# An SSM block and a gated attention block in one launch: turns placed between products, one output unit earlier, weights of the norms loaded earlier

**Profiler page.** How to read it: one execution, slowest core, us unless ns; L and a number is a source line. 1 busy time by engine, 2 the same in 40 slices (tenths; PEclk the granted TensorE clock), 3 DMA queues, 4 the chain that set the end, 5 groups by cost and what they waited for, 6 DMA issues and landing times.

```text
span 2176.6 us, 27590 instructions
## 1 busy us (share of the span) xinstructions
PE 2125.7 (98%) x9966; PEld 1691.3 (78%) x9966; DVE 1281.4 (59%) x2112; ACT 777.9 (36%) x1025; POOL 86.0 (4%) x130
## 2 busy tenths in 40 slices
PE   7999999999999999999999999989999999998999
PEld 5887877778787777777778888868877778776787
DVE  5567767677676767777852323252227777666333
ACT  5232424233242422424342212252224445664211
POOL 0000000000000000000000000000001012010000
PEclk9999999999999999999999999989999999999999
DMA  6555655455555555555463423343332332112332
GB/s 215 164 158 157 183 153 170 147 160 169 164 159 163 169 152 164 164 166 163 158 223 125 155 96 127 126 137 93 90 97 76 93 85 63 61 59 68 126 116 96
DMA packets 213857, 294.44 MB, mean 135 GB/s; under 512 B 16075, under 2 KB 150115, under 8 KB 212643
## 3 DMA queue, kind: packets, MB, share of 16 engines
q1 hardware_dynamic: 200722, 256.12, 38.0%
q0 software_dynamic: 8624, 29.04, 4.9%
q10 hardware_dynamic: 4448, 8.45, 1.1%
HBM read 273.51 MB, written 20.05 MB: 135 GB/s over the span
## 4 chain that ended last, share of the span: by engine, by line
PE 93%; DVE 3%; ACT 2%; issue 1%; DMA 1%; ACTq 0%; POOL 0%; DVEq 0%; SPq 0%; POOLq 0%
PE ps L2260 28%; PE ps L2262 28%; PE ps L2261 28%; PE ps L2348 2%; PE ps L2352 1%; PE ps L2588 1%; PE ps L2611 1%; PE ps L2500 1%; PE ps L2330 1%; PE ps L2592 1%; PE ps L2602 0%; PE ps L2425 0%; PE ps L2332 0%; DMA vrows<-in_kv_a_norm_dram 0%; DVE w_lo L1670 0%
## 5 line engine op out<-in xcount | busy, mean ns | idle before, releaser
L2260 PE MATMUL ps<-hn_hi,w_hi 128*128 128x512 f32 x1280 | 517.8, 405 | 0.8 <-DVE hn_lo L1429 0.8
L2261 PE MATMUL ps<-hn_lo,w_hi 128*128 128x512 f32 x1280 | 505.7, 395 | 0.0
L2262 PE MATMUL ps<-hn_hi,w_lo 128*128 128x512 f32 x1280 | 505.6, 395 | 0.0
L1670 DVE TENSOR_TENSOR w_lo<-w_raw,w_hi 128x1024 fp32r<-128x1024 f32 x174 | 213.3, 1228 | 428.6 <-ACT w_hi L1052 426.7
L1052 ACT ACTIVATE w_hi<-w_raw 128x1024 fp32r<-128x1024 f32 x174 | 183.6, 1059 | 486.4 <-PE ps L2262 444.8
L1419 DVE TENSOR_TENSOR w_lo<-w_raw,w_hi 128x1024 fp32r<-128x1024 f32 x162 | 198.0, 1222 | 227.9 <-ACT w_hi L925 227.2
L925 ACT ACTIVATE w_hi<-w_raw 128x1024 fp32r<-128x1024 f32 x162 | 171.0, 1057 | 433.1 <-PE ps L2262 419.3
L2260 PEld LDWEIGHTS ps<-hn_hi,w_hi 128*128 128x128 f32 x1280 | 240.2, 188 | 63.1 <-issue 3.8
L2261 PEld LDWEIGHTS ps<-hn_lo,w_hi 128*128 128x128 f32 x1280 | 240.2, 188 | 60.7 <-issue 5.0
L2262 PEld LDWEIGHTS ps<-hn_hi,w_lo 128*128 128x128 f32 x1280 | 240.0, 187 | 58.7
L2260 PE MATMUL ps<-w_hi,y_hi 128*128 128x512 f32 x512 | 204.7, 400 | 7.5 <-DVE y_lo L1679 7.5
(11 more groups left out here) (368 smaller groups left out, 2662.3 us busy)
## 6 DMA issues: line engine op xcount, KB each, us to landing
ada_raw<-in_w_ada_dram SPq DMA_DIRECT2D x128, 384.0 KB, 3.3
w_raw<-in_ssm_w_in_dram SPq DMA_DIRECT2D x96, 512.0 KB, 4.5
w_raw<-in_ssm_w_in_dram SPq DMA_DIRECT2D x128, 256.0 KB, 4.1
w_raw<-in_w_in_dram SPq DMA_DIRECT2D x64, 512.0 KB, 3.9
w_raw<-in_ssm_w_out_dram SPq DMA_DIRECT2D x60, 512.0 KB, 3.7
csb<-cs_rows POOLq DMA_DIRECT2D x32, 512.0 KB, 7.1
w_raw<-in_w_out_dram SPq DMA_DIRECT2D x32, 512.0 KB, 4.2
y_rows<-yt POOLq DMA_DIRECT2D x8, 1024.0 KB, 4.7
```

The lines of the kernel that those rows point to most:

```text
L1670: nc.vector.tensor_tensor(w_lo[:, slot, :], w_raw[:, slot, :], w_hi[:, slot, :].bitcast(F32), ALU.subtract).then_inc(lo_ready, 1)
L2260: nc.tensor.matmul(out_, a_hi, b_hi, start=start, stop=False)
L2261: nc.tensor.matmul(out_, a_hi, b_lo, start=False, stop=False)
L2262: return nc.tensor.matmul(out_, a_lo, b_hi, start=False, stop=stop)
```

**Timings so far.**

| | before |
|---|---|
| median of 3 runs | 2178.76 us |
| the profiled execution's own time | 2178.15 us |
| its span | 2176.6 us |
| TensorE (PE) busy | 2125.7 us, 98% |
| VectorE (DVE) busy | 1281.4 us, 59% |
| ScalarE (ACT) busy | 777.9 us, 36% |
| GpSimd (POOL) busy | 86.0 us, 4% |
| share of TensorE in the chain that ended last | 93% |
| granted TensorE clock, mean of the span | 0.992 |

**Reference program.**

```python
hn = rmsnorm(x, ln_g)
proj = hn @ ssm_w_in                    # 2048 -> 4096 (z) + 6144 (x, B, C) + 64 (dt)
xbc = silu(causal_conv(proj[xbc]))      # 4 taps
y = ssd_chunked_scan(xs * dt, dt * a, B, C) + d_skip * xs     # 8 groups, 64 heads of 64
y = rmsnorm(y * silu(z), norm_g)
x1 = rmsnorm(x + y @ ssm_w_out, final_g)                      # 4096 -> 2048

shift, scale, gate = split(silu(c) @ w_ada + b_ada)
h = rms_norm(x1) * (1 + scale) + shift
xr, gr, qc, kvc, kr, ga = split(h @ w_in)                     # 2048 -> 4160
y_rnn = rg_lru(conv(xr)) * silu(gr)
q, kv = rms_norm(qc) @ w_uq, rms_norm(kvc) @ w_ukv            # 8 heads, 128 + 64 / 128 + 128
q_nope, k_nope, q_pe, k_pe = rms-normed with gains, rope on the last two
y_att = causal_softmax(q @ k / sqrt(192)) @ v * silu(ga)
out = x1 + gate * (concat(y_rnn, y_att) @ w_out)
```

**Patch.**

- Beginning: TensorE first turns the identity 30 times, then turns each tile of x once it is normed, with 14, 14, 7 and 8 more turns of the identity behind the tiles; the weight row's turn comes behind the second tile. The first weight unit's load stands right behind the loads of x. ScalarE takes each root right behind its square, and VectorE leaves the last two quarters of the last tile for later. Blocks 5 to 7 are turned between the products of the first unit, which wait for one block at a time.
- Last scan: a ninth output unit stands behind the last chunk's sum (step 13), and y_hi(0) and y_lo(0) stand ahead of the gate z.
- Middle: four blocks are turned ahead of the first product; each later block is turned behind the products of the block four before it. ScalarE modulates block kb + 1 ahead of h_hi of block kb; VectorE scales the second quarter of all tiles ahead of the first h_lo and makes the second ada columns later. Eight identity turns stand in the second ada piece and twelve behind it.
- Attention: the gains of the q and k norms are loaded before the recurrence, into other tiles (cols and x1_part in place of ysq and a tile of their own); the first pair's root comes ahead of its q copies. In the last pair the turns of the probabilities take banks 7 and 6 in turn in place of 6 alone, qpe goes to bank 5, one of its output tiles moves ahead of its first score, and the y2 blocks are made in another order.
- Some tiles (tri, prep, csb) change places in SBUF; the tiles' sizes stay.

The core of the diff:

```diff
...
-LAST_SCAN = (1, 2, 4, 5, 7, 8, 10, 11)
+LAST_SCAN = (1, 2, 4, 5, 7, 8, 10, 11, 13)
...
+def qpe_bank(g):
+    return 5 if g == PAIRS - 1 else 2
...
-    return 6 if p == PAIRS - 1 else 5 + j % 2
+    return 7 - j % 2 if p == PAIRS - 1 else 5 + j % 2
...
         sp.dma_start(xt[:, t, :], x[0, t * P:(t + 1) * P, :]).then_inc(x_landed[t], 16)
+    for h in range(2):
+        at = 2 * D_INNER + h * GROUPS * P
+        sp.dma_start(unit_ap(w_raw, 0)[:, :, h * P:(h + 1) * P], w_in_rows[:, 0:UKT, at:at + P]
+                     ).then_inc(raw_landed[0], 16)
     sp.wait_ge(rows_zeroed, 1)
...
+    for k, gain in enumerate((q_norm_nope_2, k_norm_nope_2)):
+        pool.dma_start(gain_c[:, k:k + 1], gain[0].rearrange("(c o) -> c o", o=1)).then_inc(gains_landed, 16)
+    for at, gain in ((gain_q, q_norm_rope_2), (gain_k, k_norm_rope_2)):
+        pool.dma_start(at, gain[0].partition_broadcast(P)).then_inc(gains_landed, 16)
     with pool.Fori(0, RNN_BLOCKS) as j:
...
     pool.wait_ge(rnn_done, RNN_BLOCKS)
-    for k, gain in enumerate((q_norm_nope_2, k_norm_nope_2)):
-        pool.dma_start(gain_c[:, k:k + 1], gain[0].rearrange("(c o) -> c o", o=1)).then_inc(gains_landed, 16)
-    for k, gain in enumerate((q_norm_rope_2, k_norm_rope_2)):
-        pool.dma_start(gain_b[:, k * ROPE:(k + 1) * ROPE], gain[0].partition_broadcast(P)
-                       ).then_inc(gains_landed, 16)
     st.done(nc.gpsimd.memset(maskn[:], 0.0))
...
                              ).then_inc(xss_ready, 1)
-        if t:
-            x_std(t - 1)
-    x_std(NT - 1)
+        x_std(t)
...
             if prev and u == 0:
+                if not cur:
+                    y_hi(0)
                 z_tanh(gp, 1)
...
                 j = LAST_SCAN.index(u)
-                y_hi(j)
+                if j:
+                    y_hi(j)
                 out1_hi(0, j + AHEAD)
...
     act.wait_ge(yt_ready, GROUPS * NQ)
-    for j in range(Y_HALF // 2, Y_HALF):
+    for j in range(len(LAST_SCAN), Y_HALF):
         if j == Y_HALF // 2 + 1:
...
     act.wait_ge(ada_cols_ready, 2)
-    for kb in range(KB + 1):
-        if kb < KB:
-            act.wait_ge(h_turned, kb + 1)
-            if kb >= 4:
-                act.wait_ge(h_lo_ready, kb - 3)
-            nc.scalar.activation(h_mod[:, kb % 4, :], ps[:, 4 + kb % 4, :], ACT.Identity,
-                                 bias=shc[:, kb:kb + 1], scale=scc[:, kb:kb + 1]).then_inc(h_mod_ready, 1)
-        if kb:
-            act.wait_ge(h_mod_ready, kb)
-            nc.scalar.activation(h_hi[:, kb - 1, :], h_mod[:, (kb - 1) % 4, :], ACT.Copy
-                                 ).then_inc(h_hi_ready, 1)
-        if kb in (UKT, 2 * UKT):
-            u = kb // UKT + 1
+    def modulate(kb):
+        act.wait_ge(h_turned, kb + 1)
+        if kb >= 4:
+            act.wait_ge(h_lo_ready, kb - 3)
+        nc.scalar.activation(h_mod[:, kb % 4, :], ps[:, 4 + kb % 4, :], ACT.Identity,
+                             bias=shc[:, kb:kb + 1], scale=scc[:, kb:kb + 1]).then_inc(h_mod_ready, 1)
+    def make_h_hi(kb):
+        act.wait_ge(h_mod_ready, kb + 1)
+        nc.scalar.activation(h_hi[:, kb, :], h_mod[:, kb % 4, :], ACT.Copy).then_inc(h_hi_ready, 1)
+    modulate(0)
+    make_h_hi(0)
+    modulate(1)
+    for kb in range(1, KB):
+        if kb + 1 < KB:
+            modulate(kb + 1)
+        make_h_hi(kb)
+        if kb in (3, 7):
+            u = (kb + 1) // UKT + 1
             split_hi(U_RNN + u, u, landed_before(U_RNN) + 1)
...
+        def norm_root():
+            act.wait_ge(root_asked, g + 4)
+            nc.scalar.activation(nrm[:], nrm[:], ACT.Sqrt).then_inc(root_done, 1)
+        if g == 0:
+            norm_root()
         act.wait_ge(q_turned, g + 1)
...
             read_tile(g + 1, 0)
-        act.wait_ge(root_asked, g + 4)
-        nc.scalar.activation(nrm[:], nrm[:], ACT.Sqrt).then_inc(root_done, 1)
+        if g:
+            norm_root()
         if g + 1 < PAIRS:
...
             if g + 1 == PAIRS and k in (4, 5):
-                make_y2_hi(k - 4)
-            if not cur and k < 6:
-                for b in range(2 * k + 2, 2 * k + 4):
+                for b in range(2 * k - 8, 2 * k - 6):
+                    make_y2_hi(b)
+            if not cur and k < 5:
+                for b in range(2 * k + 4, 2 * k + 6):
                     make_y2_hi(b)
...
-    def x_scale(t):
+    def x_recip(t):
         dve.wait_ge(root_done, t + 1)
         st.wait()
-        for n in range(NT if t == NT - 1 else 1):
-            size = TCOL if t == NT - 1 else D
-            at = slice(n * size, (n + 1) * size)
-            nc.vector.tensor_scalar(xt[:, t, at], xt[:, t, at], xrs[:, t:t + 1], None, ALU.mult
-                                    ).then_inc(x_normed, 1)
...
+    def x_scale(t, at):
+        nc.vector.tensor_scalar(xt[:, t, at], xt[:, t, at], xrs[:, t:t + 1], None, ALU.mult
+                                ).then_inc(x_normed, 1)
+    for t in range(NT - 1):
+        x_var(t)
+        x_recip(t)
+        x_scale(t, slice(0, D))
     dve.wait_ge(cols_turned, 1)
     nc.vector.tensor_copy(cols[:, 0:P], ps[:, 7, 0:P]).then_inc(cols_ready, 1)
-    x_var(0)
-    for t in range(1, NT):
-        x_var(t)
-        x_scale(t - 1)
-    x_scale(NT - 1)
+    x_var(NT - 1)
+    x_recip(NT - 1)
+    for n in range(2):
+        x_scale(NT - 1, slice(n * TCOL, (n + 1) * TCOL))
     dve.wait_ge(cols_ready, 1)
...
                                        ).then_inc(hn_lo_ready, 1)
+        if kb in (2, 3):
+            x_scale(NT - 1, slice(kb * TCOL, (kb + 1) * TCOL))
...
             if prev and u == 0:
+                if not cur:
+                    dve.wait_ge(z_acc_freed, 2 * GROUPS - 1)
+                    dve.sem_inc(d_bank_freed, NT)
+                    y_lo(0)
                 z_silu(gp, 1)
-                if not cur:
-                    dve.wait_ge(z_acc_freed, 2 * GROUPS)
-                    dve.sem_inc(d_bank_freed, NT)
             if cur and u in ADA_SLOTS:
...
             if not cur and u in LAST_SCAN:
-                y_lo(LAST_SCAN.index(u))
+                if LAST_SCAN.index(u):
+                    y_lo(LAST_SCAN.index(u))
                 out1_lo(0, LAST_SCAN.index(u) + AHEAD)
...
     st.done(mean_eps(x1rs, x1ss, D))
-    ada_cols(1)
     dve.wait_ge(x1g_squared, NT * OUT_PANELS)
...
     nc.vector.scalar_tensor_tensor(x1rr, x1gs, 1.0 / D, x1rr, ALU.mult, ALU.add).then_inc(root_asked, 1)
+    ada_cols(1)
     dve.wait_ge(root_done, NT + 2)
...
         scale_x1(0, t)
+    for t in range(NT):
+        scale_x1(1, t)
     for kb in range(KB):
...
             st.done(nc.vector.reciprocal(x1rs, x1rs))
-        if kb < KB - 4:
-            scale_x1(kb // 4 + 1, kb % 4)
+        if kb < KB - 8:
+            scale_x1(kb // 4 + 2, kb % 4)
         dve.wait_ge(h_hi_ready, kb + 1)
...
-            for b in range(2, 6):
+            for b in range(4, 6):
...
-            make_y2_lo(0)
-            make_y2_lo(1)
+            for b in range(4):
+                make_y2_lo(b)
...
-            for b in range(10, 14):
-                make_y2_lo(b)
...
             k_sums(g)
-            pair_lo(g * 4 + 6)
+        else:
+            make_y2_lo(10)
+            make_y2_lo(11)
         head_out(p, 0)
         if cur:
+            pair_lo(g * 4 + 6)
             norms(g)
...
             pair_lo(PAIRS * 4 + 7)
+            make_y2_lo(12)
+            make_y2_lo(13)
         head_out(p, 1)
...
-    pe.wait_ge(gain_rows_landed, GAIN_ROWS * 16)
-    nc.tensor.transpose(ps[:, 7, 0:P], vrows[:, 0, :], ident[:]).then_inc(cols_turned, 1)
+    def keep_running(turns):
+        for _ in range(turns):
+            nc.tensor.transpose(ps[:, 1, 0:P], ident[:], ident[:])
+    keep_running(30)
     for t in range(NT - 1):
...
             turn_x(t, kb)
+        if t == 1:
+            pe.wait_ge(gain_rows_landed, GAIN_ROWS * 16)
+            nc.tensor.transpose(ps[:, 7, 0:P], vrows[:, 0, :], ident[:]).then_inc(cols_turned, 1)
+        keep_running((14, 14, 7)[t])
     for kb in range(X_EARLY):
         turn_x(NT - 1, kb).then_inc(x_turned, 1)
+    keep_running(8)
...
     pe.wait_ge(cols_ready, 1)
-    for kb in range(X_EARLY, 2 * UKT):
-        turn_block(kb)
...
         pe.wait_ge(lo_ready, g * GU + u + 1)
-        if isinstance(g, int) and g == 0 and u < UPP:
-            pe.wait_ge(hn_lo_ready, (u + 1) * UKT)
+        first = isinstance(g, int) and g == 0
         bank = Z_BANK[1] if p == 4 else 2 * (p % 2)
...
                 w = [unit_ap(r, s)[:, k, n * P:(n + 1) * P] for r in (w_hi, w_lo)]
+                if first and p == 0 and n == 0:
+                    pe.wait_ge(hn_lo_ready, kb + 1)
                 mm = three(ps[:, bank + n, :], *w, hn_hi[:, kb, :], hn_lo[:, kb, :],
                            kb == 0, kb == KB - 1)
+                if first and p == 0 and n == 0 and kb < 2 * UKT - X_EARLY:
+                    turn_block(X_EARLY + kb)
         mm.then_inc(unit_used, 1)
...
-    for u in range(Y_HALF // TKT, OUT1_UPP):
```

(52 more changed lines are left out.)

**Predicted.** TensorE was taken as the bound, busy for 2125.7 of 2176.6 us. Beginning 2.5, end of scan 8, middle 9 and attention 4.5, less 1 for identity turns, gave 23 us off 2178.8: 2156 us, range 2148 to 2168.

**Effect.** New time over old: 0.9856, so faster.

The changed kernel takes 2147.56 us (median of four runs, 2146.13 to 2150.04) against 2178.70 us before (four runs): the ratio is 0.9856 (95% interval 0.9839 to 0.9873), so 31.1 us less. The prediction was 2156 us with a range that began at 2148; the gain of 31.1 us stands against 23 forecast.

The account below looks back on a forecast made before the run.

Parts of the forecast that it names:

- The attention: First and last pair: less idle time ahead of the first k turns and fewer waits for pt_even, 4.5 us for both.
- The last pair's term: Last pair of the attention: the second turn bank takes away most of the 3.1 us of waits for pt_even.
- The first pair's mechanism: First pair of the attention: gains landed long before take away the idle time ahead of its k turns, 2.4 us.
- The beginning: Before the first product: turning each tile of x once normed, with other turns moved later, starts products 2.5 us earlier.
- the identity turns: Added turns of the identity: they cost about 1 us where they don't fall in idle time.
- The end of the scan: Two waits for y_lo and low clock after: early y blocks remove the first, the ninth unit covers the second; 8 us.
- The middle: Stretch without products from 1416.3 us: four blocks turned first, first product near 1421.7, later turns between products; 9 us.

**Why the gain was larger than predicted.**

The kernel gained 31.1 us mainly because independent products and turns were put where TensorE had waited. In the profiled executions the span fell by 30.5 us and TensorE's idle time by 29.8 us (50.9 to 21.1), at equal busy time. That overstates the idle time's part, as some of it is only filled by turns of the identity, which do no work. Without any of these the span was 2150.9 us and TensorE busy for 2120.6: 25.7 us less than before for the same 9966 matmuls, of which 20.6 us were idle time and 5.1 us busy time. Busy time fell because some waits are followed by a stretch at half clock. Such stretches held 26.7 us of TensorE's busy time before (end of the scan 5.2, first ada piece 3.4, middle 7.9, recurrence, first and last pair 3.4 each) and 6.8 us in the changed kernel (3.4 at the first ada piece and 3.4 behind the second). Half of the difference, some 10 us, is an estimate of what the clock gave; the other two thirds are waits. The prediction had the filled waits as its mechanism, with a clock's share at the end of the scan and in the middle, and said 23 us.

- **The attention was the step that failed.** It was forecast to give 4.5 us: 2.4 us from the gains loaded early, and the rest from most of the 3.1 us that the turns of probabilities waited for the one bank. It gave 10.7 us: 9.0 in the last pair, 1.55 in the first, 0.2 between. The last pair's term had priced one kind of wait of three. These two stood in the kernel before as well:

```profile
PE ps L2260 <- DVE c_lo L2099: 2.5, 1, 2.5
...
PE ps L2588 <- ACT qpt L1296: 1.4, 1, 1.4
```

  The output tile that moved ahead of the first score stands where TensorE waited for qpt, and what it waited for as c_lo is one of the y2 blocks, which the changed kernel makes earlier. With the last pair alone put back as before, all three waits returned and the pair took 7.4 us more; with only the bank put back it took 2.9 us more, so the order is worth 4.5 us. The other 1.6 of the 9.0 us look like luck: the kernel before has a stretch at half clock behind its wait for c_lo, and the run with the last pair put back has the same wait and no such stretch.
- **The first pair's mechanism was wrong.** The gains loaded early were to end the idle time ahead of the first k turns (2.4 us). The wait there is still 1.7 us, and another one, at the first product of the pair, grew from 0.8 to 1.5 us, by as much as this one shrank. Before:

```profile
PE ps L2260 <- issue: 0.8, 1, 0.8
```

  So these turns stand as far ahead of before as the work in front of the pair, 19.8 us both. The traces show two things that ate the gain. ScalarE's root is done 1.6 us before VectorE takes it up, since VectorE makes two w_lo (2.4 us) in between. And with the gains already there GpSimd works on turn_q beside VectorE's c_lo, for which the pair's first product waits (it starts 0.1 us behind the last one in both kernels). Before, and then in the changed kernel:

```profile
1833.65 2.73 DVE L1889 SCALAR_TENSOR_TENSOR c_lo<-qkvc,cols,c_hi 128x512 fp32r<-128x512 f32 x4
```

```profile
1813.85 3.38 DVE L1922 SCALAR_TENSOR_TENSOR c_lo<-qkvc,cols,c_hi 128x512 fp32r<-128x512 f32 x4
1814.14 3.40 POOL L880 TENSOR_TENSOR turn_q<-rope_t,cols 128x128 f32<-128x128 f32 x4
```

  One c_lo takes 0.75 us without GpSimd's turn_q beside it and 0.94 us with it, in all seven traces with the change; no run isolates this. What the stage gained, 1.55 us, is a stretch at half clock that the trace before has right behind the wait for kv_even, and none of the seven traces has (seven us from the k turns, before and in the changed kernel):

```profile
1855.80:1862.80 7.00, 7.00 (x39) 6.81 (x40) 1.05 (x5) 3.54 (x6) 0.00 (x0) 0.76 0.15 56
```

```profile
1835.97:1842.97 7.00, 7.00 (x48) 6.77 (x49) 1.64 (x7) 5.09 (x9) 0.00 (x0) 1.00 0.22 80
```

  No run separates the gains from the root that moved with them.
- **The beginning came to its number by luck, and the identity turns were sized wrong.** The beginning was forecast to give 2.5 us from its order alone, and the identity turns to cost 1 us; the beginning gave 2.65 us. Without any of the 93 turns of the identity the first product still started 3.6 us earlier than before, but then one block's products and turns took 2.13 us in place of 1.12, until the clock rose, and the second projection unit started 0.4 us later than before. So the order alone gave nothing by then, and the identity turns were worth 3.0 us with it; what they would give in the old order was not run. In the middle they were worth 0.3 us, and eight of them cost 0.4 us in the second ada piece. The Trainium skill ("TensorE: Matmul & The Clock Gate", What's actually happening) says that the half rate is the default and that activity releases it. The trace without the identity turns agrees, with products 0.43 us apart and then 0.233.
- **The end of the scan came near its number, with two misses that nearly cancel.** 8 us were forecast and 7.6 came. The y blocks made ahead of the gate were to remove a wait of 3.3 us; they gave 1.8 us, since 1.6 us of it stay. The ninth output unit was to be worth the other wait of 4.2 us and 1.2 us of clock. With eight output units in place of nine, 6.25 us were lost again, that wait and the low clock behind it.
- **The middle was 1 us short.** The forecast of 9 us had the first product 7.9 us earlier. It came 7.7 us earlier (1429.6 to 1412.1 us is 17.5, less 9.8 by which the work in front of it had moved), and the whole stage gave 7.9 us, net of the 0.4 us of the identity turns. With TensorE's order alone as before the stage lost 4.9 us, with the other two engines' order alone as before 5.3 us: either order alone kept no more than 3.0 us of the 7.9.
- **Some of the difference is not the change's.** The recurrence was not touched and is 1.65 us shorter, because the trace before has a stretch at half clock behind a 2.1 us wait and the changed kernel's trace, with a wait of 2.2 us there, has none. Four of six kernels made from the changed one had that stretch and two had not. Such a stretch costs about 1.6 us, and the changed kernel's own runs lie 3.9 us apart. The Trainium skill ("TensorE: Matmul & The Clock Gate", What's actually happening) says that the instant at which the clock switches depends on a phase that the program does not set. That fits, but no run here isolates it.

**What to carry to other kernels.**

Where one engine is the bound, list every wait of the stage that is changed, with its length, and ask of each whether the moved work covers it; the 6.9 us missed in the last pair were mostly two rows of that list (2.5 and 1.4 us) and 1.6 us of clock. Interleaving on the bound engine paid in full only with the engines that feed it reordered as well: undoing either side alone cost about 5 of 8 us. Follow the whole chain of a wait before its price is taken: in the first pair the data that came early shifted the wait to VectorE's order and to operations that GpSimd's work beside them made longer. Idle time that could not be filled with work was worth filling with turns of the identity where dense work at half clock would have followed (3.0 us), and worth little where the clock fell all the same (0.3 us).

**What the runs showed that was not expected.**

- A wait of a given length is followed by half clock in one run and not in the next: behind the 2.5 us wait for c_lo the clock fell in the kernel before, but not with the last pair put back. The same at the untouched wait of the recurrence. In the kernel before:

```profile
1734.70:1741.70 7.00, 4.85 (x11) 2.68 (x11) 4.99 (x6) 3.89 (x5) 0.00 (x0) 0.76 0.33 92
```

and in the changed one, with the clock at 1.00:

```profile
1716.50:1721.50 5.00, 2.82 (x10) 1.65 (x10) 4.93 (x6) 3.10 (x4) 0.00 (x0) 1.00 0.10 11
```

- The view of stretches shows a granted clock of 1.00 at the very beginning, where the products of the run without identity turns are 0.43 us apart. Ahead of the first change of clock in a trace, the spacing of equal matmuls is the better witness.
- In the middle the clock fell although identity turns stood there (0.71 over 1406.3 to 1412.1): just ahead of it TensorE had spent 4 us on 32 products of one column each, with eight turns between. It was back to 1.00 by the first product. In the kernel with one turn bank, with the same turns there, it did not fall.
